# A bidirectional encoder layer on one core: squares, loads and gate products moved between engines and slots

## The chip, the cores and the metric

The program runs on one core of a Trainium2 chip, in one launch. The metric is the device time of that launch in microseconds (us). The median of three runs of the kernel before is 3120.45 us, with a lowest of 3115.97 and a highest of 3131.34.

## The reference

One encoder layer for 2048 tokens of width 1024, in float32. What matters here is the first normalisation with the projections behind it, and the gates of the RWKV-7 time mixing:

```python
h = rms_norm(x, g_mix)                    # x * rsqrt(mean(x*x) + eps) * g
proj = h @ w_in                           # columns: r k v xw xa xg | q k v of the attention
q, k = rms_norm(heads(q), q_gain), rms_norm(heads(k), k_gain)
...
w_raw = w0 + tanh(xw) @ w2                # for each of two directions
decay = exp(-exp(-softplus(-w_raw) - 0.5))
iclr  = sigmoid(a0 + xa @ a2)             # for each of two directions
kk = k * k_k
kk = kk * rsqrt(sum(kk*kk over the 64 of a head) + 1e-12)
kd = k * (1 + (iclr - 1) * k_a)           # for each direction
b  = iclr * kk                            # for each direction
gate = sigmoid(xg) @ g2
```

After that come the recurrence over the tokens, the output projection and a ConvGLU block. The change leaves them alone.

## The kernel before

The kernel is a row of blocks, each a program for the engines TensorE (PE), VectorE (DVE), ScalarE (ACT), GpSimd (POOL) and a queue of transfers (SP), with a barrier of all engines and an emptied queue behind each block. The order of the work on an engine is written out by hand; semaphores tie the engines together. Two blocks are touched.

**The first block (`first_block`)** computes h, splits it in a high and a low part (`h_hi`, `h_lo`), and projects the six tiles of the attention's q, k and v. Tokens come in four quarters of 512 (n = 0 to 3), and each quarter has six slots (m = 0 to 5), one for each tile of 128 output columns; item g is 6n + m. A slot on PE is 24 matmuls (three for each of eight parts of x) and then the head sums of the item before (`heads`, L246) or the turning of v (L254). In slot m = 2 PE also does `norm(n + 1)` (L239), which sums the squares of the next quarter over the channels, once DVE has added the eight squares up (`added`, L405). The other engines do in slot g:

- SP loads the weight tile of item g + 3 (`load_w`, L189; it waits until the tile before it is split), and in m = 0 the eight parts of the next quarter of x (`load_x`, L185); each waits for its part of `h_lo` of this quarter.
- ACT rounds the weight tile of item g + 1 (`split`, L313), squares four parts of x in m = 1 and four in m = 2 (`squares`, L296, in a ring of two tiles `sq`), takes the root for the heads of item g - 1 (`head_root`, L319) and copies and squares the product (`take`, L339 and L342). In m = 2 it takes the root of `norm` (L301), in m = 4 and 5 it makes `h_hi` (L307).
- POOL makes the low part of the weight tile of item g + 1 (`w_lo`, L377), and from m = 3 on it scales x (L373) by the reciprocal that DVE makes in m = 3 (`invert`, L394).
- DVE adds squares in m = 1 and 2, then normalises the heads of item g - 1 (`normed`, L419 and L424), and makes `h_lo` (L411) in m = 4 and 5.

**The gates block (`gates_block`)** has four quarters of tokens with eight items each (two directions by four groups), item g = 8n + i. For each item PE multiplies `p_tok` (L950) and `p_iclr` (L953), and then the running sums of the item before (`p_csum`, L941). ACT takes two sigmoids (`sig` L981, `iclr` L985). DVE makes `keep` (L1058) and `kd` (`times_k`, L1036) and copies the running sums out of PSUM (`sums_out`, L1043). POOL makes the product b (`b1`, L1013) from `iclr`, which lives in a ring of nine. Once in each quarter comes the chain of kk: POOL multiplies k by k_k (`raw`, L999) and squares it into `inv` (L1004), PE sums the squares of a head in two pairs of matmuls (`sums`, L934), ACT takes Ln and Exp of each pair with another function table (`roots`, L972 and L975), and DVE multiplies (`unit`, L1030). The tables that place these steps are:

```python
RAW_AT = {0: 1, ITEMS + 3: 2, 2 * ITEMS + 3: 3}
ROOTS_AT = {4: 0, ITEMS + 2: 1, 2 * ITEMS - 1: 2, 3 * ITEMS - 1: 3}
```

The key is an item, the value a quarter, and ITEMS is 8; `SUMS_AT` and `UNIT_AT` differ from `ROOTS_AT` only in the first quarter (5 and 6). SP saves the seven groups of each quarter (`out`, two halves; L892): seven saves in the first quarter and two in each later one, the first with csum0, b1_0, kd_0 and kk, the second with csum1, b1_1 and kd_1. The first save of the last quarter waits for the running sums, b1 and kd of item 27.

## Time and profile before

| | before |
|---|---|
| median of three runs | 3120.45 us |
| the profiled execution, its own time | 3122.23 us |
| its span, first to last instruction | 3120.4 us |
| mean granted clock of TensorE | 0.959 |
| busy PE, DVE, ACT, POOL over the span | 91%, 66%, 42%, 24% |
| first block | 0 to 215 us |
| gates block | 711 to 862 us |

The busy shares are means over all blocks, and say little on one block. A block ends for all engines at once, at its barrier; so what a block takes is set by its own longest chain, and what is saved in it moves everything behind it forward. A wait is listed under the engine that waited, and with the one that ended it. Where clocks are given, 1.00 is full speed.

### The profile page before, as it was taken

The numbers are of one execution on the slowest core, as the hardware profiler recorded it, in microseconds if no ns is written. First come the engines' busy times: TensorE is split into PE (matmuls) and PEld (weight loads), VectorE is DVE, ScalarE is ACT, GpSimd is POOL, SyncE is SP. The second block draws the span as 40 slices with busy tenths as digits, with TensorE's granted clock in tenths as the row PEclk, the third lists the DMA queues.
The fourth block names the chain that finished last, engine by engine and source line by source line (L and its number), as shares of the span: only waits on it lengthen the run. The fifth ranks groups of instructions, "written<-read, shape, count | busy, mean of one in ns | idle before, by whom it ended". The sixth has DMA issues, their size and how long they took to land. (4 is left out here: it accounts for less than half of the span.)

```text
span 3120.4 us, 64043 instructions
## 1 busy us (share of the span) xinstructions
PE 2825.6 (91%) x25602; PEld 2261.5 (72%) x25602; DVE 2073.3 (66%) x3080; ACT 1318.4 (42%) x2518; POOL 746.1 (24%) x895
## 2 busy tenths in 40 slices
PE   7889989997747999997889789999799999799999
PEld 4565578884447999997566678888588888588887
DVE  5767723336756656542644878888888888588786
ACT  4547711114433444433343444444444444344443
POOL 4547700004536677751222100000000000000000
PEclk9999999999868999998999899999899999899999
DMA  4432223224783333323555332222122222636411
GB/s 128 142 91 48 51 79 72 69 54 137 287 254 121 116 122 119 101 91 108 165 159 162 121 125 82 81 81 81 51 81 82 82 82 75 233 131 209 156 41 55
DMA packets 267680, 352.97 MB, mean 113 GB/s; under 512 B 85161, under 2 KB 167593, under 8 KB 267266
## 3 DMA queue, kind: packets, MB, share of 16 engines
q1 hardware_dynamic: 262498, 343.61, 34.2%
q10 hardware_dynamic: 4896, 5.38, 0.5%
q8 instruction: 200, 3.28, 0.4%
q14 instruction: 86, 0.70, 0.1%
HBM read 245.77 MB, written 103.14 MB: 112 GB/s over the span
## 5 line engine op out<-in xcount | busy, mean ns | idle before, releaser
L99 PE MATMUL up_p<-up_b_hi,up_a_hi 128*128 128x512 f32 x1232 | 491.7, 399 | 41.9 <-ACT inv L2264 20.8
L100 PE MATMUL up_p<-up_b_lo,up_a_hi 128*128 128x512 f32 x1232 | 491.3, 399 | 0.0
L101 PE MATMUL up_p<-up_b_hi,up_a_lo 128*128 128x512 f32 x1232 | 490.5, 398 | 0.0
L99 PEld LDWEIGHTS up_p<-up_b_hi,up_a_hi 128*128 128x128 f32 x1232 | 234.2, 190 | 102.4 <-ACT inv L2264 22.1
L100 PEld LDWEIGHTS up_p<-up_b_lo,up_a_hi 128*128 128x128 f32 x1232 | 234.4, 190 | 56.3
L101 PEld LDWEIGHTS up_p<-up_b_hi,up_a_lo 128*128 128x128 f32 x1232 | 234.3, 190 | 55.8
L2707 ACT CAST down_a_hi<-down_a 128x512 fp32r<-128x512 f32 x154 | 96.0, 624 | 260.5 <-PE down_p_x L101 144.0
L2219 ACT CAST up_a_hi<-up_a_sum 128x512 fp32r<-128x512 f32 x132 | 81.3, 616 | 223.8 <-DVE up_a_sum L2378 143.1
L2722 DVE TENSOR_TENSOR down_a_lo<-down_a,down_a_hi 128x512 fp32r<-128x512 f32 x154 | 106.5, 692 | 98.3 <-ACT down_a_hi L2707 98.3
L2289 ACT ACTIVATE up_con<-up_raw,vecs_sb 128x1023 f32<-128x1023 f32 (+1 forms) x88 | 109.7, 1246 | 125.6 <-DVE up_raw L2448 93.6
L99 PE MATMUL down_p_x<-down_b_hi,down_a_hi 128*128 128x512 f32 x352 | 138.5, 393 | 20.5 <-DVE down_b_lo L2724 20.4
L2454 DVE SCALAR_TENSOR_TENSOR up_con<-up_raw,vecs_sb,up_con 128x1023 f32<-128x1023 f32 (+1 forms) x88 | 113.1, 1285 | 65.8 <-ACT up_con L2289 65.8
L815 DVE TENSOR_SCALAR rwkv_project_mix<-rwkv_project_raw_pad,rwkv_project_keep 128x2048 f32<-128x2048 f32 x13 | 16.7, 1288 | 191.2 <-ACT rwkv_project_raw_pad L776 191.2
L776 ACT COPY rwkv_project_raw_pad<-p_rwkv 128x512 f32<-128x512 f32 x56 | 32.9, 588 | 254.9 <-PE p_rwkv L93 254.9
L101 PE MATMUL down_p_x<-down_b_hi,down_a_lo 128*128 128x512 f32 x352 | 137.5, 391 | 0.0
L100 PE MATMUL down_p_x<-down_b_lo,down_a_hi 128*128 128x512 f32 x352 | 137.5, 391 | 0.0
L595 POOL TENSOR_SCALAR attention_prob<-attention_prob,attention_inv 128x384 f32<-128x384 f32 (+1 forms) x96 | 116.8, 1233 | 59.9 <-DVE attention_inv L662 59.9
L2386 DVE TENSOR_TENSOR up_a_lo<-up_a_raw,up_a_hi 128x512 fp32r<-128x512 f32 x174 | 119.3, 686 | 12.8 <-ACT up_a_hi L2219 12.8
L1191 POOL TENSOR_TENSOR rec_V<-rec_V,rec_part 128x31 f32<-128x31 f32 (+15 forms) x217 | 122.6, 565 | 17.0
L1187 POOL TENSOR_TENSOR rec_part<-rec_W,rec_V 128x31 f32<-128x31 f32 (+15 forms) x217 | 118.0, 544 | 22.4 <-issue 6.2
L91 PE MATMUL mix_p_out<-mix_hi,mix_w_hi 128*128 128x512 f32 x256 | 109.7, 428 | 13.0 <-DVE mix_lo L1954 13.0
L1564 DVE TENSOR_SCALAR rec_E<-rec_bank,rec_masks 128x128 f32<-128x128 f32 x64 | 22.2, 350 | 147.5 <-PE rec_bank L1281 145.0
(299 smaller groups left out, 7695.3 us busy)
## 6 DMA issues: line engine op xcount, KB each, us to landing
up_a_raw<-in_w_up SPq DMA_DIRECT2D x172, 256.0 KB, 2.8
rec_inp<-gate_chunks SPq DMA_DIRECT2D x64, 512.0 KB, 3.6
down_a<-in_w_down SPq DMA_DIRECT2D x88, 256.0 KB, 9.1
down_b<-act_out SPq DMA_DIRECT2D x88, 256.0 KB, 9.4
first_w<-in_w_attn SPq DMA_DIRECT2D x24, 512.0 KB, 3.6
rkv_chunks<-rwkv_project_mix SPq DMA_DIRECT2D x12, 1024.0 KB, 6.5
gate_chunks<-gates_out SPq DMA_DIRECT2D x3, 4096.0 KB, 11.7
act_out<-up_con SPq DMA_DIRECT2D x22, 512.5 KB, 2.6
```

Source lines behind the costliest of these rows:

```text
L91: pe.matmul(out, w_hi, x_hi, start=start, stop=False)
L99: pe.matmul(out, w_hi, x_hi, start=start, stop=False, skip_group_check=True)
L100: pe.matmul(out, w_hi, x_lo, start=False, stop=False, skip_group_check=True)
L101: return pe.matmul(out, w_lo, x_hi, start=False, stop=stop, skip_group_check=True)
L595: ops.tensor_scalar(prob[:, i % PB, lo:hi], prob[:, i % PB, lo:hi], inv[:, b % 2, h:h + 1], None, ALU.mult).then_inc(S[name], 1)
L1187: ops.tensor_tensor(product, W[:, below, b].unsqueeze(2).to_broadcast([P, n, b + 1]), V[:, b, cols].unsqueeze(1).to_broadcast([P, n, b + 1 ...
L1191: op = ops.tensor_tensor(V[:, below, cols], V[:, below, cols], product, ALU.add)
L2289: nc.scalar.activation(con[:, half, 0:count(g)], raw[:, half, cols(g)], ACT.Identity, scale=cw(1, half, g), bias=cb(half, g)).then_inc(S[f ...
L2386: tt(K.a_lo[i][:, :, :], of, f32(K.a_hi[i][:, :, :]), sub).then_inc(S[f"a_lo{i}"], 1)
L2454: stt(out=to, in0=raw[:, half, cols(g, -1)], scalar=cw(0, half, g), in1=to, op0=ALU.mult, op1=ALU.add).then_inc(S[f"tap1_{c}"], 1)
L2707: nc.scalar.copy(a_hi[:, s % 2], a_operand(i, k)).then_inc(S["a_hi"], 1)
L2722: tt(a_lo[:, s % 2], a_operand(i, k), a_hi[:, s % 2].bitcast(F32), sub).then_inc(S["a_lo"], 1)
```

## The change

In the first block, the eight squares of the next quarter and their seven additions are all done in slot m = 1, where half of them were in m = 2; and SP loads x ahead of the weight tile in slot m = 0. In the gates block POOL has nothing left: the product with k_k and b1 go to DVE, the square and the copy of the running sums go to ACT. b1 of the first two quarters is done up to two to a slot once `kk` is there (`B1_AT`), of the later ones mostly one to a slot. The tables become `SQUARES_AT` (items 1, 9, 14, 22) on ACT and `RAW_AT` (start, items 7, 13, 21) on DVE. The diff:

```diff
--- before.py
+++ after.py
@@ -202,10 +202,10 @@
                     S["bias_out"], 16)
 
                 def body(g, n, m):
-                    if 2 <= g + 3 < ITEMS:
-                        load_w(g + 3)
                     if m == 0 and n + 1 < TN:
                         load_x(n + 1, range(KD))
+                    if g + 3 < ITEMS:
+                        load_w(g + 3)
                     if m >= 1 and is_qk(g - 1) and m - 1 < QK - 1:
                         q = g - 1
                         done(sp, "normed", qk_count(q) + 1)
@@ -351,8 +351,8 @@
                 def body(g, n, m):
                     if g + 1 < ITEMS:
                         split(g + 1)
-                    if n + 1 < TN and m in (1, 2):
-                        squares(n + 1, range(4 * (m - 1), 4 * m))
+                    if n + 1 < TN and m == 1:
+                        squares(n + 1, range(KD))
                     if g >= 1:
                         head_root(g - 1) if is_qk(g - 1) else copy_v(g - 1)
                     if n + 1 < TN and m >= 4:
@@ -435,8 +435,8 @@
                 low(0, range(KD))
 
                 def body(g, n, m):
-                    if n + 1 < TN and m in (1, 2):
-                        added(n + 1, range(4 * (m - 1), 4 * m))
+                    if n + 1 < TN and m == 1:
+                        added(n + 1, range(KD))
                     if n + 1 < TN and m == 3:
                         invert(n + 1)
                     if n + 1 < TN and m >= 4:
@@ -836,10 +836,15 @@
     CN = NT // L
     TT = NT // P
     ITEMS = 2 * RU
-    RAW_AT = {0: 1, ITEMS + 3: 2, 2 * ITEMS + 3: 3}
     ROOTS_AT = {4: 0, ITEMS + 2: 1, 2 * ITEMS - 1: 2, 3 * ITEMS - 1: 3}
     SUMS_AT = {5: 0, ITEMS + 2: 1, 2 * ITEMS - 1: 2, 3 * ITEMS - 1: 3}
     UNIT_AT = {6: 0, ITEMS + 2: 1, 2 * ITEMS - 1: 2, 3 * ITEMS - 1: 3}
+    SQUARES_AT = {1: 0, ITEMS + 1: 1, 2 * ITEMS - 2: 2, 3 * ITEMS - 2: 3}
+    RAW_AT = {ITEMS - 1: 1, 2 * ITEMS - 3: 2, 3 * ITEMS - 3: 3}
+    unit_at = {n: g for g, n in UNIT_AT.items()}
+    B1_AT = {}
+    for b in range(TN * ITEMS):
+        B1_AT.setdefault(max(b, unit_at[b // ITEMS] + b % ITEMS // 2), []).append(b)
     IRING = 9
     with ExitStack() as ctx:
         sb = lambda n, s: ctx.enter_context(nc.sbuf_tensor("gates_" + n, s, F32))
@@ -966,6 +971,19 @@
                 act.dma_start(tri[:, :, :].rearrange("p d t -> p (d t)"),
                               K.d["masks"][:, at:at + 2 * P]).then_inc(S["w_in"], 16)
 
+                def squares(n):
+                    done(act, "kk", n + 1)
+                    done(act, "kn", n)
+                    nc.scalar.activation(inv[:, :, :], kk[:, :, :], ACT.Square).then_inc(S["sq"], 1)
+
+                def sums_out(g, n, i, d, t):
+                    done(act, "csum", g + 1)
+                    chunks = P // L
+                    out_free(act, n)
+                    nc.scalar.copy(
+                        out[:, n % 2, t * chunks:(t + 1) * chunks, GATE[f"csum{d}"], :],
+                        p_csum[:, g % 2].rearrange("p u (c t) -> p c u t", t=L)).then_inc(S["csum_out"], 1)
+
                 def roots(n):
                     for u in range(0, RU, 2):
                         done(act, "ss", n * RU + u + 2)
@@ -978,46 +996,39 @@
                 for g, (n, i, d, j) in enumerate(items):
                     done(act, "tok_lora", g + 1)
                     done(act, "csum", g - 1)
+                    if g in SQUARES_AT:
+                        squares(SQUARES_AT[g])
                     nc.scalar.activation(sig[:, g % 2], p_tok[:, g % 2], ACT.Sigmoid).then_inc(S["sig"], 1)
                     done(act, "iclr_lora", g + 1)
                     done(act, "b1", g - IRING + 1)
                     done(act, "keep", g - IRING + 1)
                     nc.scalar.activation(iclr[:, g % IRING], p_iclr[:, g % 2], ACT.Sigmoid,
                                          bias=K.vec("a0", d * RU + j)).then_inc(S["iclr"], 1)
+                    if g >= 1:
+                        sums_out(g - 1, *items[g - 1])
                     if g < TN:
                         nc.scalar.activation(K.xg[:, g * NT:(g + 1) * NT], K.xg[:, g * NT:(g + 1) * NT], ACT.Sigmoid)
                     if g in ROOTS_AT:
                         act.preload_act_table_set("natural_log_exp_and_others")
                         roots(ROOTS_AT[g])
-
-            @block.gpsimd
-            def _(pool):
-                def raw(n):
-                    pool.wait_ge(S[f"k_in{n % 2}"], 16 * (n // 2 + 1))
-                    done(pool, "kn", n)
-                    for u in range(RU):
-                        op = nc.gpsimd.tensor_tensor(
-                            by_chunk(kk[:, u]), keys[:, n % 2, :, u, :],
-                            K.vec("k_k", u).unsqueeze(2).to_broadcast([P, CN, L]), ALU.mult)
-                    op.then_inc(S["kk"], 1)
-                    done(pool, "kk", n + 1)
-                    nc.gpsimd.tensor_tensor(inv[:, :, :], kk[:, :, :], kk[:, :, :], ALU.mult).then_inc(S["sq"], 1)
-
-                raw(0)
-                for g, (n, i, d, u) in enumerate(items):
-                    if g in RAW_AT:
-                        raw(RAW_AT[g])
-                    done(pool, "iclr", g + 1)
-                    done(pool, "kn", n + 1)
-                    out_free(pool, n)
-                    nc.gpsimd.tensor_tensor(out[:, n % 2, :, group(f"b1_{d}") + u, :], by_chunk(iclr[:, g % IRING]),
-                                            out[:, n % 2, :, group("kk") + u, :], ALU.mult).then_inc(S["b1"], 1)
+                sums_out(len(items) - 1, *items[-1])
 
             @block.vector
             def _(dve):
                 nc.vector.memset(row[64:128, 0:NT], 1.0).then_inc(S["ones"], 1)
                 nc.vector.tensor_scalar(less[:, :], K.vec("k_a"), -1.0, 1.0, ALU.mult, ALU.add).then_inc(
                     S["less"], 1)
+
+                def raw(n):
+                    dve.wait_ge(S[f"k_in{n % 2}"], 16 * (n // 2 + 1))
+                    for u in range(RU):
+                        op = nc.vector.tensor_scalar(by_chunk(kk[:, u]), keys[:, n % 2, :, u, :], K.vec("k_k", u),
+                                                     None, ALU.mult)
+                    op.then_inc(S["kk"], 1)
+
+                def times_kk(g, n, i, d, u):
+                    nc.vector.tensor_tensor(out[:, n % 2, :, group(f"b1_{d}") + u, :], by_chunk(iclr[:, g % IRING]),
+                                            out[:, n % 2, :, group("kk") + u, :], ALU.mult).then_inc(S["b1"], 1)
 
                 def copy_row(n):
                     at = slice(n * NT, (n + 1) * NT)
@@ -1037,15 +1048,9 @@
                                             by_chunk(keep[:, g % 2]), keys[:, n % 2, :, u, :],
                                             ALU.mult).then_inc(S["kd"], 1)
 
-                def sums_out(g, n, i, d, t):
-                    done(dve, "csum", g + 1)
-                    chunks = P // L
-                    nc.vector.tensor_copy(
-                        out[:, n % 2, t * chunks:(t + 1) * chunks, GATE[f"csum{d}"], :],
-                        p_csum[:, g % 2].rearrange("p u (c t) -> p c u t", t=L)).then_inc(S["csum_out"], 1)
-
                 dve.wait_ge(S["less"], 1)
                 copy_row(0)
+                raw(0)
                 for g, (n, i, d, u) in enumerate(items):
                     if g == 1:
                         nc.vector.memset(row[64:128, NT:], 1.0).then_inc(S["ones"], 1)
@@ -1058,9 +1063,13 @@
                     nc.vector.tensor_scalar(keep[:, g % 2], iclr[:, g % IRING], K.vec("k_a", u), less[:, u:u + 1],
                                             ALU.mult, ALU.add).then_inc(S["keep"], 1)
                     times_k(g, n, i, d, u)
-                    sums_out(g, n, i, d, u)
                     if g in UNIT_AT:
                         unit(UNIT_AT[g])
+                    for b in B1_AT.get(g, ()):
+                        done(dve, "kn", items[b][0] + 1)
+                        times_kk(b, *items[b])
+                    if g in RAW_AT:
+                        raw(RAW_AT[g])
         end_phase(nc, S)
 
 
```

How the rows stand on the engines is printed below by the order of the two programs, without waits. First ACT in the first block, from the weight tile of item 2 (L313) on, slots m = 1 and m = 2 of the first quarter:

```order
 L313 CAST first_w_hi<-first_w 128x1024
-L296 ACTIVATE first_sq<-first_xt 128x512 x4
+L296 ACTIVATE first_sq<-first_xt 128x512 x8
 L319 ACTIVATE first_head_inv<-first_p_heads,vecs_sb 128x512
 L339 COPY first_raw<-first_p_proj 128x512
 L342 ACTIVATE first_head_sq<-first_p_proj 128x512
 L313 CAST first_w_hi<-first_w 128x1024
-L296 ACTIVATE first_sq<-first_xt 128x512 x4
 L319 ACTIVATE first_head_inv<-first_p_heads,vecs_sb 128x512
```

All eight squares now stand ahead of the head root, the copy of the product and the next weight tile of slot 1. Next DVE in the gates block, items 6 and 7, in the kernel before, where b1 and raw are POOL's:

```order
L1058 TENSOR_SCALAR gates_keep<-gates_iclr,vecs_sb,gates_less 128x512
L1036 TENSOR_TENSOR gates_out<-gates_keep,gates_keys 128x8x64
L1043 COPY gates_out<-gates_p_csum 128x2x256
L1030 TENSOR_TENSOR gates_out<-gates_kk,gates_inv 128x8x64 x4
L1058 TENSOR_SCALAR gates_keep<-gates_iclr,vecs_sb,gates_less 128x512
L1036 TENSOR_TENSOR gates_out<-gates_keep,gates_keys 128x8x64
L1043 COPY gates_out<-gates_p_csum 128x2x256
```

And the same two items in the changed kernel, whose line numbers differ:

```order
L1063 TENSOR_SCALAR gates_keep<-gates_iclr,vecs_sb,gates_less 128x512
L1047 TENSOR_TENSOR gates_out<-gates_keep,gates_keys 128x8x64
L1041 TENSOR_TENSOR gates_out<-gates_kk,gates_inv 128x8x64 x4
L1030 TENSOR_TENSOR gates_out<-gates_iclr,gates_out 128x8x64 x2
L1063 TENSOR_SCALAR gates_keep<-gates_iclr,vecs_sb,gates_less 128x512
L1047 TENSOR_TENSOR gates_out<-gates_keep,gates_keys 128x8x64
L1030 TENSOR_TENSOR gates_out<-gates_iclr,gates_out 128x8x64 x2
L1025 TENSOR_SCALAR gates_kk<-gates_keys,vecs_sb 128x512 x4
```

The copies have gone from DVE; two products b1 and the four of raw for the second quarter came in, raw as the last of item 7. Last ACT of the changed kernel in the gates block, from item 8 to the table load at item 10:

```order
L1001 ACTIVATE gates_sig<-gates_p_tok 128x512
L1005 ACTIVATE gates_iclr<-gates_p_iclr,vecs_sb 128x512
L983 COPY gates_out<-gates_p_csum 128x2x256
L977 ACTIVATE gates_inv<-gates_kk 128x2048
L1001 ACTIVATE gates_sig<-gates_p_tok 128x512
L1005 ACTIVATE gates_iclr<-gates_p_iclr,vecs_sb 128x512
L983 COPY gates_out<-gates_p_csum 128x2x256
L1001 ACTIVATE gates_sig<-gates_p_tok 128x512
L1005 ACTIVATE gates_iclr<-gates_p_iclr,vecs_sb 128x512
L983 COPY gates_out<-gates_p_csum 128x2x256
L1012 ACT_TABLE_LOAD
```

The copy of each item and the square (128x2048) are new there; the square stands ahead of both sigmoids of item 9, with no table load around it.

## Rows read from the trace of the kernel before

**Rows 1.** Stretch, length; PE, PEld, DVE, ACT, POOL busy; granted clock, transfers' share, GB/s.
```profile
0.00:215.00 215.00, 172.91 (x630) 120.02 (x631) 144.43 (x96) 102.77 (x157) 105.36 (x60) 0.95 0.39 125
...
711.00:862.00 151.00, 110.37 (x416) 61.65 (x416) 101.55 (x119) 70.69 (x93) 81.16 (x53) 0.88 0.61 224
```

**Rows 2.** Waits from 36 to 215 us: total, times, longest.
```profile
PE first_p_ss L239 <- DVE first_total L405: 12.2, 3, 4.2
ACT first_sq L296 <- DMA first_xt<-in_xT: 9.9, 8, 3.8
```

**Rows 3.** PE in order of time, first block: start, us, idle before it in brackets.
```profile
56.24 1.13 PE L239 MATMUL first_p_ss<-first_total,consts_sb 128*128 128x512 f32 x2 [4.07 <-DVE first_total L405]
...
100.42 1.02 PE L246 MATMUL first_p_heads<-first_head_sq,consts_sb 128*128 128x512 f32 x2
105.65 2.07 PE L239 MATMUL first_p_ss<-first_total,consts_sb 128*128 128x512 f32 x2 [4.21 <-DVE first_total L405]
113.60 1.02 PE L246 MATMUL first_p_heads<-first_head_sq,consts_sb 128*128 128x512 f32 x2
119.95 1.02 PE L246 MATMUL first_p_heads<-first_head_sq,consts_sb 128*128 128x512 f32 x2
```

**Rows 4.** SP and ACT in order of time, second quarter, at the loads and squares.
```profile
88.84 3.97 SPq L185 DMA_DIRECT2D first_xt<-in_xT  x8
...
92.83 0.63 ACT L296 ACTIVATE first_sq<-first_xt 128x512 f32<-128x512 f32 x1 [0.97 <-DMA first_xt<-in_xT]
```

**Rows 5.** DVE and POOL in order of time, same quarter.
```profile
102.53 3.06 DVE L405 TENSOR_TENSOR first_total<-first_total,first_sq 128x512 f32<-128x512 f32 x4
...
109.56 3.35 DVE L394 RECIPROCAL first_inv<-first_inv 128x512 f32<-128x512 f32 x1
...
117.34 2.40 POOL L377 TENSOR_TENSOR first_w_lo<-first_w,first_w_hi 128x1024 fp32r<-128x1024 f32 x1 [1.82 <-ACT first_w_hi L313]
```

**Rows 6.** Waits in the gates block, 711 to 862 us.
```profile
PE gates_p_ss L934 <- POOL gates_inv L1004: 11.1, 2, 6.7
PE gates_p_csum L941 <- DVE gates_out L1043: 5.0, 3, 2.4
```

**Rows 7.** Instructions of two tiles in the gates: ns least/median/most, first and last start.
```profile
L1058 DVE TENSOR_SCALAR gates_keep<-gates_iclr,vecs_sb,gates_less x32: 530/658/3218, 717.1 to 848.5; 128x512 f32<-128x512 f32 x32
L1036 DVE TENSOR_TENSOR gates_out<-gates_keep,gates_keys x32: 691/1410/1651, 718.5 to 849.1; 128x512 f32<-128x512 f32 x32
L1043 DVE COPY gates_out<-gates_p_csum x32: 677/680/692, 719.8 to 849.7; 128x512 f32<-128x512 f32 x32
```

**Rows 8.** PE in order of time, gates block.
```profile
757.26 3.68 PE L934 MATMUL gates_p_ss<-gates_inv,consts_sb 128*128 128x512 f32 x4 [4.46 <-POOL gates_inv L1004]
...
822.79 1.98 PE L934 MATMUL gates_p_ss<-gates_inv,consts_sb 128*128 128x512 f32 x4 [1.20 <-ACT gates_inv L972]
824.61 1.02 PE L950 MATMUL gates_p_tok<-lora,gates_row 128*128 128x512 f32 x2
...
827.22 1.02 PE L950 MATMUL gates_p_tok<-lora,gates_row 128*128 128x512 f32 x2
...
846.12 1.13 PE L941 MATMUL gates_p_csum<-gates_tri,gates_sig 128*128 128x128 f32 x8 [0.32 <-DVE gates_out L1043]
```

**Rows 9.** ACT in order of time: a copy in the first block, a sigmoid, steps of a root.
```profile
48.18 0.58 ACT L339 COPY first_raw<-first_p_proj 128x512 f32<-128x512 f32 x1
...
741.05 0.68 ACT L985 ACTIVATE gates_iclr<-gates_p_iclr,vecs_sb 128x512 f32<-128x512 f32 x1
...
821.62 1.11 ACT L972 ACTIVATE gates_inv<-gates_p_ss,vecs_sb 128x1024 f32<-128x1024 f32 x1 [4.44 <-PE gates_p_ss L934]
...
827.03 1.28 ACT L981 ACT_TABLE_LOAD   x1
```

**Rows 10.** SP at the gates block's end; busy time and transfers of 842 to 850 us.
```profile
840.78 9.97 SPq L892 DMA_DIRECT2D gate_chunks<-gates_out  x2
...
842.00:850.00 8.00, 4.92 (x29) 3.48 (x27) 7.86 (x12) 2.04 (x4) 2.53 (x2) 0.97 1.02 409
```

## Prediction

> **What bounds the kernel now.** I read the busy time by stretch first. Two blocks are touched: the first, 215 us long with PE busy 172.9 of them, and the gates, 151 us with PE busy 110.4, at a granted clock of 0.88 [rows 1]. POOL is busy 81 us of the gates. So PE is the busiest in both, and what counts is where PE stands still or runs at the lower of its two levels, 1.2 GHz.
>
> Then the waits. In the first block PE waited three times, 12.2 us in all, for the sum of the squares, and ACT waited eight times, 9.9 us in all, for x to square [rows 2]. In order of time the wait of the second quarter is 4.21 us ahead of the norm; from one head sum to the next, across this norm, PE takes 100.42 to 113.60, so 13.2 us, and the next slot takes 6.35 (113.60 to 119.95) [rows 3]. The norm itself adds about 0.5 (the head sum's row shows 1.02 for two passes that overlap; I take one pass). Of the 6.85 beyond a plain slot, 4.2 is the wait and most of the rest the lower clock behind it. The first quarter shows the same, a wait of 4.07 [rows 3].
>
> In the gates PE waited twice, 11.1 us in all, for POOL's squares, and three times, 5.0 in all, for DVE's copy of the running sums [rows 6]. POOL also slows DVE: `keep` takes 530 ns at best, 658 in the median and 3218 at most, `kd` 691 at best and 1410 in the median, on tiles of one shape [rows 7]. Last, the end: the first save of the last quarter is issued at 840.78 and the second ends its issue 9.97 later; from 842 to 850 the transfers run at a share of 1.02 and 409 GB/s [rows 10]. The two hold 4 and 3 times 1.05 MB (512 tokens x 512 channels x 4 bytes), 7.34 MB, so 17.9 us at 409 GB/s, with the start 840.8 to about 861: the end of the block hangs on when item 27 is ready, more than on item 31.
>
> **First block, priced.** Nothing is added but an order. SP issues x ahead of the weight tile, and so no longer waits for that tile's split: in the second quarter x goes out at 88.84 now [rows 4]; `h_lo`, which frees its tiles, is done in the slot before, some 3 us earlier. The weight tile behind it waits for its own split as before, so it comes no later. Squares can then start when ACT has finished the split, about 91.9 instead of 92.83, and no longer wait for x. One addition takes 0.77 us (3.06 for four [rows 5]) and a square 0.63 [rows 4]; with two tiles in the ring, eight squares and seven additions take about 7.4 us, so DVE has the sum at 99.3 instead of 105.6 (102.53 + 3.06). PE reaches the norm at about 100.9, and the wait of 4.2 is gone.
>
> What is late next: on ACT, the head root, the take and the split of the slot stand behind the eight squares. ACT ends its squares at 98.6, then root 0.6, take 1.1, split 1.0 makes 101.3, and POOL's low part (2.40 [rows 5]) 103.7. PE could start the slot at 101.4 and starts at 103.8, against 106.7 before (105.65 and one pass of the slowed norm [rows 3]): 2.9 us earlier, and since the falls of these rows came behind waits of 4 and more, I count none behind 2.4, so the slot ends at 109.4 instead of 113.6, 4.2 earlier. Not all of it is kept. The next link is POOL: DVE's reciprocal `invert` stands behind two `normed` of 4.1 to 4.7 us each, starts at about 108.2 instead of 109.56, and POOL then scales two tiles (to 114.1) ahead of the weight tile of 117.34 [rows 5], which starts at 114.1: 3.2 us earlier. Everything up to the end of the quarter follows POOL and ACT from there. I take 3.2 for this quarter, 4.0 for the third, whose interval across the norm is the same within 1 us, and 5 for the first, where x can be loaded from 26 us on and DVE's sum comes at 47 while PE arrives at 52: the slot behind starts about 4.5 earlier, with the norm of 56.24 [rows 3], and loses less to the clock; of 6 so gained POOL's chain gives 5. The fourth quarter has no squares. Sum: 12 us, from 8 (if only the waits for x go, 9.9, less what is hidden) to 15 (if the whole 4.2, 4.1 and 3.9 go with some of the clock).
>
> **Gates, priced.** PE's pace is 2.61 us an item (824.61 to 827.22 [rows 8]). On DVE an item is `keep` and `kd`, 0.53 and 0.69 undisturbed [rows 7], so 1.2, and b1, a product of `kd`'s shape and views, at most 0.69; I count 0.6, since the next instruction begins before the row of one ends. That makes 1.8, and 2.4 with two b1. `unit`, four more such products, adds 2.4, and raw four instructions once a quarter. ACT has two sigmoids, at most 0.68 each [rows 9], and the copy. I price the copy at 0.58 from ACT's copy of 512 columns out of PSUM [rows 9]; from above, 0.68, what DVE takes for the very same view [rows 7]: at most 2.1 us in all. Both stay below 2.61, so neither paces. [...]
>
> The square of 128x2048 on ACT isn't shown: 0.63 for 512 columns and 1.11 for 1024 [rows 4, 9] give 2.0 to 2.1, and it needs no table load, by the order printed above. Raw isn't shown on DVE either. It is a TENSOR_SCALAR like `keep`, 0.53, or at worst as slow as the two-input form, 0.69 [rows 7]: 2.2 to 2.8 for four; I take 2.2, the same instruction. The Trainium skill's VectorE: DVE Perf Modes, The perf-mode tier table, gives float32 tensor_scalar twice the rate of tensor_tensor; by it too raw would be the cheaper form, and at tensor_tensor's price each handover below would be 0.6 later, 2 us in all.
>
> The new wait is this handover. The square of items 9, 14 and 22 stands on ACT ahead of both sigmoids of that item and waits for raw, the last of DVE's item 7, 13 and 21. DVE at item 7 is still behind. In my walk PE starts the first sums at about 731, so two pairs, two Ln and Exp, the table load and the sigmoids of items 5 and 6 bring `iclr` of item 6 to 742; DVE then takes 1.2 + 2.4 + 1.2 for item 6 and 1.2 + 1.2 + 2.2 for item 7, and raw ends at 751.5. ACT would have come to item 9 at 747.8, three items of 2.61 later less what it had to catch up; now the square ends at 753.5, the sigmoid at 754.1, and PE, which wants it at 750.3 for the running sums (a product pair behind those of item 8, 748.6), stands 3.8 us. Behind ACT queue the other sigmoid, the copy, the table load (1.28 [rows 9]) and the Ln. For items 14 and 22 the same walk gives 3.6 and 2.3. In the start the square of item 1 waits for the keys and raw, about 719.4, which delays `sig` of item 1 to 722; against it PE loses a wait of 2.4 for DVE's copy. I come out with the running sums of item 5 ending at 740.8, 1.5 us ahead of before.
>
> From there: 26 items less the last's two products, 26 x 2.61 - 1.7 = 66.2; three root passes of 6.1 each (a pair of sums 1.8, then Ln at the end of the table load, then 1.98 [rows 8]), 18.3; waits 3.8 + 3.6 + 2.3 = 9.7. 740.8 + 66.2 + 18.3 + 9.7 = 835.0 for the last running sums, against 847.25 (846.12 + 1.13 [rows 8]): 12.2 earlier. The clock: behind a wait of 4.46 the pair of sums took 3.68 instead of 1.98, and some more followed [rows 8]; about 2.8 us for each such fall, part of it beside ACT's table load. Two waits of nearly 4 us may do the same: I take 4 us of 5.6. Item 27 lies 8.7 before the last sums; its save goes out at 835 + 4 - 8.7 + 0.7 = 831 instead of 840.78, 9.8 earlier, and the transfers' 18 us follow. The one before has 3.1 MB, 8 us, and starts some 8 us earlier, so the queue is about empty. Gates: 10 us, from 4 (clock and raw at the dear end, each handover 2 later) to 17 (no wait at the handovers, clock at 1.00).
>
> **Sum.** 3122.2 - 12 - 10 = 3100, and the profiled execution stands 1.8 above the median of 3120.45, so 3098.
>
> **The rivals.**
> - The handovers cost more: every raw a few us late and PE at 1.2 GHz after each, the gates give 4 or less. For it: the clock of 0.88 in this block [rows 1] after just such waits. Time 3104 to 3108, about 3106. Chance 0.16.
> - In the first block one wait takes the other's place: ACT's split behind eight squares. Against it: the walk leaves 2.4 of 4.2, and the clock. If additions took 1.2 us beside POOL instead of 0.77, the sum would end 3 later, and so would split and slot: the block gives 3. Time 3107. Chance 0.10.
> - The handovers are free, and the block runs at PE's pace: 17 there, 14 in the first block. Time 3090. Chance 0.17.
> - Slower: the copy on ACT. It writes pieces of 64 columns at a stride, which ACT does nowhere in these rows. From 1.5 us a copy ACT sets the pace, and each 0.1 more costs 3.2 us; at 2.2 the gain of 22 is gone, at 2.7 the kernel is 16 slower, 3136. DVE's 0.68 for the same view [rows 7] speaks against it. Chance 0.05.
> - My forecast, 3093 to 3103, has 0.52.
>
> **How the numbers follow.** The range 3088 to 3110 holds the forecast, the free handovers and most of the two dear cases, about 8 in 10. Half a per cent is 15.6 us, about what a measurement of this kernel can tell from no change. Faster by more than that, below 3104.8: 0.52 + 0.17 and a third of the two dear ones, 0.77. Within it 0.18, slower 0.05.
>
> **What would show it.** PE's wait for `first_total` gone from all three norms, and one of 2 to 2.5 us for `first_w_lo` behind them; `head_sq` slots of 6.35 there. ACT's wait for x gone. In the gates no POOL row, `keep` at 0.53 and `kd` at 0.69 throughout, waits of ACT for `gates_kk` of about 4, 3 and 3 us at items 9, 14 and 22 and behind each PE waiting for `gates_sig`; the first save of the last quarter some 22 us earlier in the span. I'm wrong if ACT's copy takes over 1 us, if raw's instructions take over 0.7, or if PE's clock in the gates is no better than 0.88.

## The result and the profile after

The changed kernel takes 3100.78 us in the median of six runs (3100.05 to 3107.57), the kernel before 3122.86 in the median of six (3115.97 to 3131.34). The ratio is 0.9929, with a 95% interval of 0.9912 to 0.9945: faster by 0.7%. The forecast was 3098.0, with a range of 3088 to 3110.

| | before | after |
|---|---|---|
| the profiled execution, its own time | 3122.23 us | 3100.8 us |
| its span | 3120.4 us | 3099.0 us |
| mean granted clock | 0.959 | 0.963 |
| first product of the gates starts at | 712.7 us | 702.9 us |
| the gates block, from there to the first load of the recurrence | 149.6 us | 137.5 us |
| all that comes behind it | 2258.1 us | 2258.6 us |

The lower three rows divide the 21.4 us between the spans: 9.8 came ahead of the gates, 12.1 in them, and nothing behind. The same marks are used for every kernel below. They are finer than the totals, but not exact: six kernels of this study whose first block is the same program reach the gates at 699.2 to 704.9 us, and what comes behind the gates, which none of them touches, took 2256.8 to 2268.0 us in the thirteen that are shown, the kernel before among them. Five whose gates block is the changed one took 135.4 to 137.5 us in it.

The windows of the two blocks come first (start and end, length, busy PE, PEld, DVE, ACT, POOL, granted clock, the transfers' share, GB/s), to be set against [rows 1]:

```profile
0.00:205.00 205.00, 169.39 (x633) 116.97 (x634) 149.59 (x97) 103.50 (x157) 104.62 (x60) 0.98 0.42 131
702.90:840.40 137.50, 106.68 (x416) 61.06 (x416) 77.02 (x135) 91.85 (x129) 0.07 (x1) 0.91 0.67 245
```

In the gates POOL is empty, ACT has become the second busiest engine, and PE has the clock at 0.91 instead of 0.88. In the first block the clock rose from 0.95 to 0.98. The waits of the first block, to be set against [rows 2] (total, times, longest):

```profile
PE first_p_proj L91 <- POOL first_w_lo L377: 15.7, 13, 1.6
...
ACT first_raw L339 <- DMA q_dram<-first_raw: 12.6, 5, 4.2
...
ACT first_sq L296 <- DVE first_total L405: 8.6, 15, 2.1
```

Two more waits of the kernel before, from the list that [rows 2] is taken from:

```profile
PE first_p_proj L91 <- POOL first_w_lo L377: 10.1, 8, 1.6
...
ACT first_raw L339 <- DMA q_dram<-first_raw: 2.1, 1, 2.1
```

PE's 12.2 us for the sum and ACT's 9.9 us for x are both gone from the list. PE's wait for the low part of the weights has grown from 10.1 to 15.7 us, in small pieces, and there is a wait that was not in the forecast: ACT for the save of q, 12.6 us in five pieces, where it was 2.1 us, once. The second quarter shows how it comes about. First PE and ACT in order of time, behind the eighth square:

```profile
96.66 1.02 PE L239 MATMUL first_p_ss<-first_total,consts_sb 128*128 128x512 f32 x2
99.06 0.50 PE L91 MATMUL first_p_proj<-h_hi,first_w_hi 128*128 128x512 f32 x1 [1.37 <-POOL first_w_lo L377]
```

```profile
101.77 0.59 ACT L339 COPY first_raw<-first_p_proj 128x512 f32<-128x512 f32 x1 [4.22 <-DMA q_dram<-first_raw]
102.25 0.61 ACT L342 ACTIVATE first_head_sq<-first_p_proj 128x512 f32<-128x512 f32 x1
102.74 0.69 ACT L301 ACTIVATE first_inv<-first_p_ss,vecs_sb 128x512 f32<-128x512 f32 x1
103.31 1.06 ACT L313 CAST first_w_hi<-first_w 128x1024 fp32r<-128x1024 f32 x1
```

Then DVE and SP in the same stretch:

```profile
87.58 1.95 DVE L405 TENSOR_TENSOR first_total<-first_sq 128x512 f32<-128x512 f32 x1 [3.19 <-ACT first_sq L296]
90.29 4.68 DVE L405 TENSOR_TENSOR first_total<-first_total,first_sq 128x512 f32<-128x512 f32 x6 [0.76 <-ACT first_sq L296]
94.89 3.35 DVE L419 RECIPROCAL first_head_inv<-first_head_inv 128x512 f32<-128x512 f32 x1
98.27 1.29 DVE L424 SCALAR_TENSOR_TENSOR first_raw<-first_raw,first_q_gain,first_head_inv 128x512 f32<-128x512 f32 x1
```

```profile
99.58 0.33 SPq L212 DMA_DIRECT2D q_dram<-first_raw  x1
```

The norm no longer waits (4.21 us at 105.65 in [rows 3]). But DVE now normalises slot 0's q behind all seven additions, at 98.27. SP saves it at 99.58, and ACT, which wants that tile of `first_raw` for slot 2, stands until 101.77. Behind it in ACT's row are the root of the norm and the split of the next weight tile, 103.31, and behind that POOL's low part.

In the gates the waits from 702 to 840 us answer to [rows 6]:

```profile
PE gates_p_csum L946 <- ACT gates_sig L1001: 9.0, 5, 2.8
...
ACT gates_inv L977 <- DVE gates_kk L1025: 8.1, 3, 4.0
PE gates_p_ss L939 <- ACT gates_inv L990: 7.7, 4, 2.2
```

The 11.1 us for POOL's squares have become 9.0 us for ACT's sigmoids. What made 6.5 of these is the second row: ACT waits for raw ahead of the square, 1.45 us in the start, 2.60 at item 9, 4.01 at item 14, and once more at item 22 (2.87 us at 793.33, put down to PE in the list, but raw ended at 793.2). The other 2.48 is a wait at item 5, behind the first sums, where no raw stands in the way. The durations of the tiles, to be set against [rows 7] (ns, least/median/most):

```profile
L1063 DVE TENSOR_SCALAR gates_keep<-gates_iclr,vecs_sb,gates_less x32: 533/546/548, 708.9 to 825.2; 128x512 f32<-128x512 f32 x32
L1047 DVE TENSOR_TENSOR gates_out<-gates_keep,gates_keys x32: 691/693/694, 709.5 to 825.8; 128x512 f32<-128x512 f32 x32
```

The same of the tile `gates_kk`, for raw and the square:

```profile
L1025 DVE TENSOR_SCALAR gates_kk<-gates_keys,vecs_sb x16: 478/480/485, 707.4 to 792.7; 128x512 f32<-128x512 f32 x16
...
L977 ACT ACTIVATE gates_inv<-gates_kk x4: 1909/1910/1912, 709.1 to 793.3; 128x2048 f32<-128x2048 f32 x4
```

With nothing on POOL the spread of these rows is gone: `keep` takes 548 ns at most and `kd` 694. And PE in order of time at items 5, 9 and 14, to be set against [rows 8]:

```profile
729.67 1.81 PE L946 MATMUL gates_p_csum<-gates_tri,gates_sig 128*128 128x128 f32 x8 [2.48 <-ACT gates_sig L1001]
...
743.39 1.16 PE L946 MATMUL gates_p_csum<-gates_tri,gates_sig 128*128 128x128 f32 x8 [1.34 <-ACT gates_sig L1001]
...
748.42 1.98 PE L939 MATMUL gates_p_ss<-gates_inv,consts_sb 128*128 128x512 f32 x4 [2.16 <-ACT gates_inv L990]
...
765.46 1.16 PE L946 MATMUL gates_p_csum<-gates_tri,gates_sig 128*128 128x128 f32 x8 [2.75 <-ACT gates_sig L1001]
...
770.50 3.36 PE L939 MATMUL gates_p_ss<-gates_inv,consts_sb 128*128 128x512 f32 x4 [2.16 <-ACT gates_inv L990]
```

Handovers that cost 1.34 and 2.75 us, where 3.8 and 3.6 were forecast; and behind the longer one the second pair of sums takes 3.36 us instead of 1.98, at a mean granted clock of 0.57. The first row is a fall of its own: the running sums of item 5 take 1.81 us instead of 1.16, and the granted clock from 729.6 to 733 us is 0.56. In the kernel before the same sums stood behind a wait of 2.49 and took 1.16.

### The profile page after: what moved, and what is told of

Its sections match the earlier page's. It is cut to its first block and busy times, and to the rows that moved or that the text cites. A ratio compares the mean times of both kernels' runs of the same rounds, so it can differ in the third digit from the quotient of the medians.

```text
span 3099.0 us, 64028 instructions
## 1 busy us (share of the span) xinstructions
PE 2816.5 (91%) x25602; PEld 2258.5 (73%) x25602; DVE 2054.4 (66%) x3096; ACT 1341.6 (43%) x2554; POOL 665.8 (21%) x843
## 5 line engine op out<-in xcount | busy, mean ns | idle before, releaser
L99 PE MATMUL up_p<-up_b_hi,up_a_hi 128*128 128x512 f32 x1232 | 490.8, 398 | 43.5 <-ACT inv L2273 22.4
L1196 POOL TENSOR_TENSOR rec_part<-rec_W,rec_V 128x31 f32<-128x31 f32 (+15 forms) x217 | 117.7, 542 | 22.6 <-issue 6.4
L2395 DVE TENSOR_TENSOR up_a_lo<-up_a_sum,up_a_hi 128x512 fp32r<-128x512 f32 x132 | 91.4, 693 | 42.1 <-ACT up_a_hi L2228 32.9
```

The costliest lines, as they stand in the source:

```text
L99: pe.matmul(out, w_hi, x_hi, start=start, stop=False, skip_group_check=True)
L1196: ops.tensor_tensor(product, W[:, below, b].unsqueeze(2).to_broadcast([P, n, b + 1]), V[:, b, cols].unsqueeze(1).to_broadcast([P, n, b + 1 ...
L2395: tt(K.a_lo[i][:, :, :], of, f32(K.a_hi[i][:, :, :]), sub).then_inc(S[f"a_lo{i}"], 1)
```

## The experiments

My theory after the result: the two blocks gained by separate means. In the first, joining the squares took away the norm's wait, x ahead took away ACT's wait for x, and the save of q gives some of it back. In the gates, DVE freed of POOL's interference and a shorter chain of kk gain, and the handover of raw from DVE to ACT keeps some 9 us back. The rival for the gates: that POOL's absence is what counts, so that anything given back to it costs. The rival for the first block: that x ahead alone, or joining alone, does it all. Eleven kernels were run. All are told as edits of the changed kernel; the three columns of marks are of the profiled execution, in us, the ratio is to runs of the kernel before on the same chip. The runs were made on more than one chip, and the kernel before had medians from 3122.40 to 3127.27 us on them, so kernels are best compared by the ratio and by the marks. The changed kernel was not timed again beside the others.

| kernel | gates start at | gates block | behind it | median us | ratio, 95% interval |
|---|---|---|---|---|---|
| after | 702.9 | 137.5 | 2258.6 | 3100.78 | 0.9929 [0.9912, 0.9945] |
| first_only | 702.1 | 150.2 | 2260.1 | 3112.08 | 0.9952 [0.9933, 0.9971] |
| gates_only | 713.5 | 136.5 | 2259.8 | 3111.58 | 0.9952 [0.9932, 0.9971] |
| no_x_ahead | 706.3 | 136.4 | 2265.5 | 3107.75 | 0.993 [0.9909, 0.9952] |
| x_ahead_only | 709.8 | 135.6 | 2256.8 | 3107.08 | 0.9937 [0.9917, 0.9958] |
| b1_pool | 704.6 | 141.1 | 2259.3 | 3106.95 | 0.9943 [0.993, 0.9956] |
| kk_pool | 699.9 | 128.1 | 2258.7 | 3091.64 | 0.9895 [0.988, 0.9909] |
| copy_dve | 699.2 | 149.7 | 2266.3 | 3116.94 | 0.9975 [0.9967, 0.9984] |
| raw_early | 704.9 | 128.7 | 2264.6 | 3093.92 | 0.9895 [0.9879, 0.991] |
| ring3 | 695.7 | 135.4 | 2262.5 | 3095.55 | 0.9903 [0.9887, 0.9918] |
| both | 696.7 | 128.1 | 2268.0 | 3092.91 | 0.9881 [0.9861, 0.99] |
| kkpool_ring3 | 697.7 | 126.3 | 2263.4 | 3090.92 | 0.9897 [0.9881, 0.9914] |

**Each block by itself.** `first_only` has the gates block of before, `gates_only` the first block of before; the tables of the gates tell them apart (here from the changed kernel to `first_only`):

```diff
-    SQUARES_AT = {1: 0, ITEMS + 1: 1, 2 * ITEMS - 2: 2, 3 * ITEMS - 2: 3}
-    RAW_AT = {ITEMS - 1: 1, 2 * ITEMS - 3: 2, 3 * ITEMS - 3: 3}
+    RAW_AT = {0: 1, ITEMS + 3: 2, 2 * ITEMS + 3: 3}
...
```

> The first block of the changed kernel with the gates block of the kernel before. My theory is that the two parts are independent, since a barrier stands between them: the start of the gates block moves from 712.7 to 702.9 us as in the changed kernel, and the gates block takes its old 149.5 us, so the kernel stands 10 us below the one before (about 3112). The rival is that part of the gain sits in the blocks between or behind and needs both parts: then the sum of this run's gain and that of the kernel with the gates alone falls short of 22 us by 3 or more.

> The gates block of the changed kernel with the first block of the kernel before. By my theory 12 us below the kernel before (about 3110), with the gates block 137.5 us from PE's first product to the next block's first load, the PE waits for gates_sig at items 9, 14 and 22 of 1.3, 2.8 and 1.6 us as in the changed kernel. By the rival (the parts act on each other) the gain differs from 12 by 3 or more.

Each gains 0.48%, with the other block as it was before (713.5 against 712.7 at the start of the gates, 150.2 against 149.6 in them). So the blocks are independent by their marks, and each holds about half of the gain. The two gains add up to 0.96%, and the 0.71% of the whole change was measured against other runs; the intervals overlap. In us the medians lie 15.2 and 15.7 below that of the kernel before on this chip (3127.27, with runs from 3120.95 to 3139.59), where 10 and 12 were expected. By the letter of its expectation, the total of `gates_only` would speak for the rival; its marks don't (PE's waits at items 9 and 14 are 1.34 and 2.76 us, as in the changed kernel), and totals with such a spread don't settle 3 us.

**Joined without x ahead, and x ahead without joining.** `no_x_ahead` puts the loads back behind the weight tile:

```diff
+                    if 2 <= g + 3 < ITEMS:
+                        load_w(g + 3)
                     if m == 0 and n + 1 < TN:
                         load_x(n + 1, range(KD))
-                    if g + 3 < ITEMS:
-                        load_w(g + 3)
```

> The changed kernel with SP's order of before in the first block: the weight tile of item g + 3 is loaded ahead of the eight parts of x. The squares stay joined in one slot. If the gain in the first block comes from the squares standing together, it stays, but for x that comes late: x is issued some 7 to 12 us later in each quarter, the squares wait for it as before (9.9 us in all on ACT), and with all eight in one slot everything behind them on ACT, the next split among it, is later by that wait. I expect PE to wait 4 us or more in each of the three quarters again and the first block 8 to 12 us longer than in the changed kernel, so all of its gain gone. The rival is that the loads don't matter, since transfers land within 4 to 7 us: then 0 to 3 us longer.

`x_ahead_only` divides squares and additions among two slots again:

```diff
-                    if n + 1 < TN and m == 1:
-                        squares(n + 1, range(KD))
+                    if n + 1 < TN and m in (1, 2):
+                        squares(n + 1, range(4 * (m - 1), 4 * m))
...
-                    if n + 1 < TN and m == 1:
-                        added(n + 1, range(KD))
+                    if n + 1 < TN and m in (1, 2):
+                        added(n + 1, range(4 * (m - 1), 4 * m))
```

> The changed kernel with the squares and additions split in two slots as before; x is loaded ahead. If joining is what takes PE's wait for the norm away, the wait of about 4 us a quarter stays and the first block is 7 to 10 us longer than in the changed kernel: the second four squares still stand behind a head root and a normed of DVE (4.6 us). The rival is that the early x alone does it: the wait falls below 2 us a quarter and the block is within 3 us of the changed kernel's.

With x late but joined, the gates start only 3.4 us later than in the changed kernel. The waits of `no_x_ahead` from 36 us on (PE's and ACT's) show why the expectation was missed: ACT waits for x again, but PE has no wait for `first_total`; it stands at the low part of the weights 1.8 us longer instead, in one more piece. I had expected all of the first block's gain to go.

```profile
PE first_p_proj L91 <- POOL first_w_lo L377: 17.5, 14, 1.6
...
ACT first_sq L296 <- DMA first_xt<-in_xT: 8.9, 7, 4.0
```

With x ahead but apart, the gates start 6.9 later. The norm's wait is back, 8.8 us in three pieces; this is PE of `x_ahead_only` in the fourth quarter's norm, at 2.08 us instead of 1.02 for the same pair:

```profile
153.04 2.08 PE L239 MATMUL first_p_ss<-first_total,consts_sb 128*128 128x512 f32 x2 [3.20 <-DVE first_total L405]
```

The totals of the two can't be told apart (their intervals cover each other), and the start of the gates spreads over 5.7 us for one and the same first block. A finer mark is PE's head sums (or its turning of v), from one slot to the slot six later, in the profiled execution, in us:

| first block of | slot 1 to 7 | 7 to 13 | 13 to 19 | 19 to the last |
|---|---|---|---|---|
| before | 49.26 | 49.33 | 50.04 | 29.80 |
| before (in `gates_only`) | 50.22 | 50.51 | 48.96 | 31.03 |
| after (six kernels) | 44.2, once 46.08 | 47.07 to 47.19 | 47.01 to 47.14 | 28.9 to 31.3 |
| `no_x_ahead` | 48.09 | 47.70 | 47.13 | 29.38 |
| `x_ahead_only` | 47.53 | 48.53 | 48.18 | 30.07 |
| `ring3` (three kernels) | 45.2 | 45.22 to 45.28 | 45.23 to 45.30 | 27.66 |

Joining is worth 3.3, 1.4 and 1.1 us here (`x_ahead_only` against after) (1.4 instead of 3.3 if the 46.08 is taken for after). X ahead is worth 2 to 3.9 us in the first interval, 0.5 to 0.6 in the second and next to nothing in the third. So both count, neither rival stands, and x ahead matters almost only for the first load.

**Three tiles for the raw product.** `ring3` takes away the wait for the save of q by another tile; `first_total` moves to a part of `k_t` that is free then, to make room:

```diff
-        raw = sb("raw", [P, 2, NT])
+        raw = sb("raw", [P, 3, NT])
...
-                    if is_qk(g - 2):
-                        if (g - 2) % MT < QK - 1:
+                    if is_qk(g - 3):
+                        if (g - 3) % MT < QK - 1:
...
```

> The changed kernel with three tiles for the first block's products (raw) instead of two, each with its own count of saves, and the sum of squares kept in the still unused last quarter of k_t to make room. In the changed kernel ACT waits 4.2 us in the second and the third quarter at the take of slot 2, until the save of slot 0's q has left the tile; that save is late because its normed stands behind all seven additions. The split of the weight tile behind it is late and PE waits 1.2 us at slot 4. By my theory this wait is the 2 us by which the first block gained less than I had forecast: it goes, and the first block is 2 to 3 us shorter (PE's waits for first_w_lo of 15.7 us in all fall by about 2.5). The rival is that POOL's scaling holds the chain anyway: within 0.7 us.

The waits of ACT in `ring3` from 36 to 200 us:

```profile
ACT first_head_inv L320 <- PE first_p_heads L247: 44.4, 15, 5.3
ACT h_hi L308 <- POOL first_xt L374: 15.7, 15, 1.8
ACT first_sq L297 <- DVE k_t L406: 8.6, 15, 2.1
...
ACT first_raw L340 <- PE first_p_proj L93: 0.9, 1, 0.9
```

There is no wait for `q_dram` any more, PE's wait for the low part falls from 15.7 to 13.3 us, and in three kernels with this first block (`ring3`, `both`, `kkpool_ring3`) the gates start at 695.7 to 697.7, below all six with the first block of the change (699.2 to 704.9). The table above sizes it: the save of q cost 1.9 us in the second interval and 1.8 in the third, with a spread of 0.2 at most in either group. What rises in its place is ACT's wait for POOL's scaling of x, from 9.2 to 15.7 us. The median is 5 us below that of the change; the two intervals of the ratio overlap a little, so the total alone would not show it.

**What goes back to another engine in the gates.** `copy_dve` has the copy of the running sums on DVE, behind `kd`, as before:

```diff
-                    if g >= 1:
-                        sums_out(g - 1, *items[g - 1])
...
                     times_k(g, n, i, d, u)
+                    sums_out(g, n, i, d, u)
```

> The changed kernel with the copy of the running sums back on DVE. DVE then has 2.4 to 3.0 us for an item against PE's 2.61, so that it falls behind where two b1 stand in a slot, and raw comes 0.6 us later for each item it is behind: I expect each handover 1 to 3 us later and the block 3 to 7 us longer. The rival is that DVE has room (it idles 25 us for iclr in the changed kernel): within 1.5 us.

Its waits in the gates:

```profile
ACT gates_inv L977 <- DVE gates_kk L1014: 23.4, 4, 8.8
DVE gates_out L1025 <- PE gates_p_csum L946: 20.6, 9, 6.7
PE gates_p_csum L946 <- ACT gates_sig L993: 18.6, 4, 6.7
```

The block takes 149.7 us, as much as before the change. DVE's own instructions are still at their best (`keep` 532/541/549 ns), so it isn't their speed; raw comes up to 8.8 us too late for ACT, since DVE waits 20.6 us for PE's running sums, ahead of raw in its row. My expectation of 3 to 7 us was too low: I had priced the copies' time, not what stands behind them.

`b1_pool` gives b1 back to POOL, without the chain of kk:

```diff
-                    for b in B1_AT.get(g, ()):
-                        done(dve, "kn", items[b][0] + 1)
-                        times_kk(b, *items[b])
...
+            @block.gpsimd
+            def _(pool):
+                for g, (n, i, d, u) in enumerate(items):
+                    done(pool, "iclr", g + 1)
+                    done(pool, "kn", n + 1)
+                    out_free(pool, n)
+                    nc.gpsimd.tensor_tensor(out[:, n % 2, :, group(f"b1_{d}") + u, :], by_chunk(iclr[:, g % IRING]),
...
```

> The changed kernel with the product b1 back on POOL, item by item behind the unit of its quarter; raw stays on DVE, square and copy on ACT. My theory is that the gates' gain came from taking raw and the square off POOL, whose 32 products b1 (1.3 to 1.5 us each) fit in PE's 2.61 us an item. Then DVE is 0.6 us an item shorter, so raw comes up to 1.2 us earlier, but keep and kd lengthen again where POOL is busy (keep's median of 544 ns back to over 600, kd's over 1.2 us), and the block stays within 3 us of the changed kernel's 137.5. The rival is that b1 on POOL was what cost: then the block is 6 us or more longer.

`kk_pool` does the opposite: raw and the square on POOL, b1 on DVE:

```diff
-                    if g in SQUARES_AT:
-                        squares(SQUARES_AT[g])
...
-                raw(0)
...
-                    if g in RAW_AT:
-                        raw(RAW_AT[g])
...
+            @block.gpsimd
+            def _(pool):
+                for n in range(TN):
+                    pool.wait_ge(S[f"k_in{n % 2}"], 16 * (n // 2 + 1))
+                    done(pool, "kn", n)
...
+                    done(pool, "kk", n + 1)
+                    nc.gpsimd.tensor_tensor(inv[:, :, :], kk[:, :, :], kk[:, :, :], ALU.mult).then_inc(S["sq"], 1)
```

> The changed kernel with raw and square back on POOL, as early as their tiles are free; b1 stays on DVE, the copy on ACT. POOL needs 4.7 to 5.3 us for raw and 3.6 to 3.9 for the square behind each unit, 9 us together. By my theory (what is on POOL is slow, but what sets the time is when the square is ready against item 9, 14 and 22), the first handover is about where it was: unit ends at 735.5 in the changed kernel, so the square ends at about 745 against 742.8, and in the later quarters 5 us before PE wants it; the PE waits for the square of the second quarter by about 0.5 to 2 us, none in the others, and keep is over 3 us once in each quarter while POOL squares. Block within 3 us of 137.5, likelier shorter than longer. The rival is that the squares have to be off POOL: 6 us or more longer.

The waits in the gates of `b1_pool`:

```profile
ACT gates_inv L977 <- DVE gates_kk L1034: 15.9, 4, 6.3
...
PE gates_p_csum L946 <- ACT gates_sig L1001: 13.9, 5, 5.1
```

It takes 141.1 us in the gates, 3.6 more than the change and above the 135.4 to 137.5 of all five kernels with that block, so between my 3 and the rival's 6: DVE is slowed again (`keep` 533/934/1599 ns), so that raw comes later, and ACT and PE wait longer for it. The totals of the two can't be told apart. `kk_pool` takes 128.1, 9.4 less, where I had expected it within 3, and its total is below that of the change by more than their spreads (3088.46 to 3092.35 against 3100.05 to 3107.57; the intervals of the ratio don't touch either). PE's waits in its gates:

```profile
PE gates_p_ss L939 <- ACT gates_inv L985: 4.8, 4, 1.2
PE gates_p_ss L939 <- POOL gates_inv L1020: 4.1, 2, 4.0
PE gates_p_csum L946 <- ACT gates_sig L994: 2.5, 1, 2.5
```

PE waits for POOL's squares once, 3.95 us at 741.25, and afterwards never more than 0.17; in the kernel before it was 11.1 us [rows 6]. Raw and the square on POOL are the instructions of before, so their slowness alone did not make the chain late. What differs is what stands ahead: POOL has no b1 in its row, and DVE no copies. That speaks against the rival, and also against the part of my theory by which the chain had to leave POOL. Which of the two moves does it isn't shown: no run has the chain on POOL, b1 on DVE and the copy on DVE too.

POOL still slows DVE, and here one can see how. DVE and then POOL of `kk_pool`, at the chain of the last quarter:

```profile
782.89 1.26 DVE L1061 TENSOR_SCALAR gates_keep<-gates_iclr,vecs_sb,gates_less 128x512 f32<-128x512 f32 x1
784.19 3.97 DVE L1046 TENSOR_TENSOR gates_out<-gates_keep,gates_keys 128x512 f32<-128x512 f32 x1
788.08 0.68 DVE L1029 TENSOR_TENSOR gates_out<-gates_iclr,gates_out 128x512 f32<-128x512 f32 x1
```

```profile
778.63 5.24 POOL L1015 TENSOR_TENSOR gates_kk<-gates_keys,vecs_sb 128x512 f32<-128x512 f32 x4 [17.38 <-DMA gates_keys<-rkv_chunks]
783.95 3.66 POOL L1020 TENSOR_TENSOR gates_inv<-gates_kk 128x2048 f32<-128x2048 f32 x1
```

A product of two tiles on DVE that starts beside POOL's square of 3.66 us takes 3.97 instead of 0.69: it stands still until the square is done. The Trainium skill's SBUF — State Buffer, SBUF: two separate sides, says that DVE and GpSimd share a pair of ports as an exclusive lock, held for a whole instruction, and that a VectorE operation with two inputs in SBUF needs it against a GpSimd operation that reads SBUF. The trace agrees; beside an earlier square, of 3.93 us, a b1 of DVE took 4.08. But DVE had 25.1 us of waiting for `iclr` in the changed kernel and still has 12.4 in this one, so these 3.3 us a quarter are hidden.

**Raw a slot earlier, and the joined versions.** `raw_early` keeps the split of the change, and does raw one item earlier in the second and third of its places, and ahead of b1 in all:

```diff
-    RAW_AT = {ITEMS - 1: 1, 2 * ITEMS - 3: 2, 3 * ITEMS - 3: 3}
+    RAW_AT = {ITEMS - 1: 1, 2 * ITEMS - 4: 2, 3 * ITEMS - 4: 3}
...
+                    if g in RAW_AT:
+                        raw(RAW_AT[g])
                     for b in B1_AT.get(g, ()):
...
-                    if g in RAW_AT:
-                        raw(RAW_AT[g])
```

> The changed kernel with raw of the third and fourth quarter one item earlier on DVE (items 12 and 20) and raw ahead of the products b1 of its item. By my theory the PE waits of 1.34, 2.75 and 1.61 us for gates_sig behind the squares, and the lower clock behind two of them (second pair of sums 3.36 and 2.97 us where 1.98 is the rule), come from raw being late; they go: PE's waits at items 9, 14 and 22 below 0.5 us each, the waits of ACT for gates_kk (8.1 us in all) below 1.5, and the block 7 to 10 us shorter. The rival is that PE then waits in the same places for something else (b1 later by 1.7 us fills the ring of iclr, or the third quarter's keys are not there), with less than 3 us gained.

PE's waits in its gates:

```profile
PE gates_p_ss L939 <- ACT gates_inv L990: 7.0, 4, 2.2
PE gates_p_csum L946 <- ACT gates_sig L1001: 3.6, 3, 2.5
```

Of 9.0 us for the sigmoids 3.6 are left, and 2.5 of these are one wait at item 5 that the change has too (2.48). ACT's wait for raw fell from 8.1 to 4.4, not below the 1.5 that I had expected. The block is 8.8 us shorter, as expected. This is the handover priced by itself. (The profiled execution is the slowest of the four, 3099.93 us against a median of 3093.92; its gates block is no part of that, with 128.7 here and 128.1 in `both`.)

`both` is `ring3` with the gates of `raw_early`, `kkpool_ring3` is `ring3` with those of `kk_pool`; their diffs are the ones above.

> The changed kernel with both edits: raw earlier in the gates, and three tiles for the products in the first block. By my theory the two add: 9 to 12 us below the changed kernel, about 3090. If they don't, the gain is that of the larger one alone.

> The first block with three tiles for the raw product and the gates with raw and square on GpSimd, each of which was timed alone. If the two blocks are independent, the gates block takes 128 us, the gates start at about 696 and the median comes at about 3086, 5 below the kernel with GpSimd's kk alone (3091.64) and 9 below the one with three raw tiles (3095.55). Rival: the rest of the program takes up what the first block gives (2268 instead of 2259 after the gates, as it was once), and the median is within 2 us of 3092.

Both have the blocks that were expected (696.7 and 128.1; 697.7 and 126.3), but the medians don't follow: 3092.91 and 3090.92, where `kk_pool` with the first block of the change has 3091.64. What comes behind the gates took 2268.0 and 2263.4 us instead of 2258.7. So the rival noted for `kkpool_ring3` holds: its median is within 2 us of 3092. By its median `both` is 8 us below the change instead of 9 to 12, by its ratio 15; so the totals don't say whether the two gains add. Whether the rest takes up these us for a cause of its own, or by its spread, stays open: `raw_early` and `copy_dve`, with another first block, show 2264.6 and 2266.3 too. `kkpool_ring3` has the lowest median and `both` the lowest ratio, but these two and `kk_pool` can't be told apart. `kk_pool` and `kkpool_ring3` lie 9 and 10 us below the change by their medians; by the ratio `kk_pool` is clear of it, and the interval of `kkpool_ring3` overlaps at the edge.

## Why the prediction was right

The sum was 12 for the first block and 10 for the gates; 9.8 and 12.1 were measured, 22 against 21.4. Each size was off by 2 us, in opposite directions: that the total came out within 1 us is luck, the mechanisms are not. The medians say the same, 22.4 forecast and 22.1 measured; of the 2.8 us between 3098.0 and 3100.78, 2.4 are the kernel before, whose median moved from 3120.45 with three runs to 3122.86 with six.

- **What bounds it.** Right: PE, where it stood still or ran at the lower level. The four waits that the prediction names are gone, and nothing behind the blocks changed.
- **First block, x ahead.** Right in its mechanism: x is issued ahead of the tile of weights, and ACT doesn't wait for it. `no_x_ahead` puts its worth at 3 to 4 us, nearly all in the first quarter.
- **First block, the second quarter.** Priced at 3.2 us; from slot 7 to slot 13 PE took 49.33 us before and 47.17 after, so 2.2. The third, priced at 4, gave 3.0 (50.04 to 47.06). The first, priced at 5, gave 5.4 by the start of slot 7 (88.49 to 83.13), of which 0.3 was there before any wait for squares. The wait for the low part behind the norm was to be 2 to 2.5 us and was 1.37, with another of 1.20 a slot later (106.85); so that slot took 7.83 us (104.63 to 112.46) and not the 6.35 that the prediction gave as a sign. The mis-sized term is what is late behind it: the walk had head root, take and split on ACT behind the squares, and not the save of q, on which the next take waits 4.2 us. The row that warned of it was there: `normed` stands behind the additions on DVE, and the prediction counted that for `invert` alone. `ring3` shows the term: without that wait the second and third quarter take 1.9 and 1.8 us less, about what each fell short of its price (1.05 and 1.0) and somewhat more.
- **Gates, the work on DVE and ACT.** Right within 0.2 us: the copy on ACT 0.59 (0.58 forecast), the square 1.91 (2.0 to 2.1), `keep` 0.546 and `kd` 0.693 throughout, b1 0.685. Raw was priced at 2.2 for four and took 1.67 in the row, 480 ns each. By the Trainium skill's VectorE: DVE Perf Modes, The perf-mode tier table, tensor_scalar in float32 has twice the rate of tensor_tensor; 480 against 690 ns for the same 512 columns bears out the direction, and no more than a factor of 1.4 for whole instructions.
- **Gates, the handovers.** Priced at 3.8, 3.6 and 2.3 us of PE, measured 1.34, 2.75 and 1.61. This is the term that made the gates better than forecast, 5.7 for 9.7. Raw was 0.5 cheaper, and I let DVE start late into items 6 and 7; together that is 0.9 us at item 9. The other 1.5 there is no merit of the change: PE itself came 39.2 us behind the start of the block to the running sums, where the walk had 37.6, behind the fall at item 5 that is told in the next point. `raw_early` shows that the wait is what the prediction took it for: taken away, the block gains 8.8 us, 5.4 of them in PE's wait for the sigmoids (9.0 to 3.6) and 0.7 in that for the Ln; of the other 2.7, 0.7 is the second pairs of sums (7.60 us for three, against 8.31), and 2.0 I have not taken apart.
- **Gates, the clock.** Priced at 4 us for two falls. Two came where they were forecast, at two of the three handovers (items 14 and 22): 3.36 and 2.97 us for a pair of sums of 1.98, with slower products behind them, 3.5 us together. A third came at item 5, which the walk did not have: the running sums and the two pairs of products behind them (1.91 and 1.24 us instead of 1.02 each) took 1.8 us more. That makes some 5 us; the granted clock is 0.91.
- **Gates, the root passes.** Priced at 6.1, measured 5.9 from the first pair of sums (744.38) to the products behind the second (750.24).
- **The end of the block.** The first save of the last quarter goes out at 818.19 instead of 840.78, 22.6 us earlier in the span, as the prediction gave for a sign. From there to the end of the block it is 22.2 us, before 21.5 (the prediction had some 20); the transfers' share from 819 to 827 us is 1.01 at 400 GB/s. The forecast took the transfers to set the end from item 27 on, and they do.

Of the rivals, the copy on ACT at over 1.5 us can be put aside, with 0.59 measured. Handovers that leave the gates 4 us or less, and a first block of 3, are put aside by 12.1 and 9.8; the second named a real thing, one wait taking another's place, at a smaller size. Free handovers were priced at 17 us for the gates; with the handover shortened or avoided they gave 20.9 (`raw_early`) and 21.5 (`kk_pool`). So that rival was sized too low, and it is a possible kernel, not the one that was made. `copy_dve` adds what the prediction did not say: with raw on DVE, the gates' gain hangs on the copy's move. With that undone, DVE is no slower and POOL is empty, and nothing of the 12 us is left.
